# First loads split by tile, and the tokens stored inside the last MLP stage

**Trace summary.** How to read it: one execution, slowest core, us unless ns; L and a number is a source line. 1 busy time by engine, 2 the same in 40 slices (tenths; PEclk the granted TensorE clock), 3 DMA queues, 4 the chain that set the end, 5 groups by cost and what they waited for, 6 DMA issues and landing times. The chain is left out here.

```text
span 2443.0 us, 34263 instructions
## 1 busy us (share of the span) xinstructions
PE 2236.0 (92%) x11788; PEld 1615.3 (66%) x11788; DVE 1213.2 (50%) x2761; ACT 547.1 (22%) x1292; POOL 153.7 (6%) x277
## 2 busy tenths in 40 slices
PE   5999988888898999999989999888889889999997
PEld 4744776755544788888866457776554548888886
DVE  2544453366346654545444535525562575455444
ACT  2221322164113111100012204223541241110001
POOL 0010011322000000000000101113210000000000
PEclk9999898998898999999999999998988999999998
DMA  5213123535322022222122222335452211122121
GB/s 224 72 47 117 38 87 96 172 129 172 143 112 78 35 82 91 84 86 87 55 107 72 69 97 59 94 105 175 139 183 116 86 70 69 69 104 84 69 104 63
DMA packets 79676, 240.76 MB, mean 99 GB/s; under 512 B 13721, under 2 KB 56026, under 8 KB 68514
## 3 DMA queue, kind: packets, MB, share of 16 engines
q1 hardware_dynamic: 55170, 179.19, 20.9%
q0 software_dynamic: 12544, 41.96, 5.4%
q10 hardware_dynamic: 11808, 17.56, 2.1%
HBM read 226.59 MB, written 20.40 MB: 101 GB/s over the span
## 5 line engine op out<-in xcount | busy, mean ns | idle before, releaser
L347 PE MATMUL ps<-ring,hT 128*128 128x512 f32 (+5 forms) x1152 | 371.1, 550 | 12.1 <-issue 6.3
L347 PEld LDWEIGHTS ps<-ring,hT 128*128 128x128 f32 (+1 forms) x1152 | 176.5, 175 | 193.3 <-issue 177.9
L772 PE MATMUL ps<-ring 128*128 128x256 f32 x1024 | 270.9, 407 | 0.0
L2286 PE MATMUL ps<-hT,ring 128*128 128x272 f32 x1024 | 242.8, 395 | 1.8 <-DVEq L237 1.8
L2286 PEld LDWEIGHTS ps<-hT,ring 128*128 128x128 f32 x1024 | 195.7, 191 | 42.8 <-issue 1.2
L772 PEld LDWEIGHTS ps<-ring 128*128 128x128 f32 x1024 | 196.0, 202 | 29.8 <-issue 4.5
L263 POOL DMA_DIRECT2D ring<-in_cx x128 | 69.2, 540 | 1426.9 <-issue 1282.5
L2432 PE MATMUL ps<-ring,arena 128*128 128x256 f32 x640 | 148.3, 380 | 2.2 <-DVEq L237 2.2
L2432 PEld LDWEIGHTS ps<-ring,arena 128*128 128x128 f32 x640 | 121.3, 190 | 21.0 <-issue 4.6
L2286 PE MATMUL ps<-arena,ring 128*128 128x272 f32 x512 | 122.7, 393 | 3.5 <-DVE arena L2347 3.5
L347 PE MATMUL ps<-hT,ring 128*128 128x272 f32 x512 | 117.7, 392 | 0.0
(11 more groups left out here) (430 smaller groups left out, 3223.7 us busy)
## 6 DMA issues: line engine op xcount, KB each, us to landing
ring<-in_wst SPq DMA_DIRECT2D x52, 2048.0 KB, 8.0
ring<-in_cx POOLq DMA_DIRECT2D x128, 128.0 KB, 2.3
ring<-in_cx SPq DMA_DIRECT2D x128, 128.0 KB, 2.0
ring<-in_kx SPq DMA_DIRECT2D x128, 64.0 KB, 1.9
ring<-in_kx POOLq DMA_DIRECT2D x128, 64.0 KB, 2.2
ring<-in_mkv SPq DMA_DIRECT2D x4, 2048.0 KB, 7.7
out_win_s<-in_win SPq DMA_DIRECT2D x16, 508.0 KB, 7.7
ring<-in_ahead SPq DMA_DIRECT2D x3, 2048.0 KB, 7.5
```

The costliest lines, as they stand in the source:

```text
L347: ins = nc.tensor.matmul(bank[rows, 0:n], a, b, start=(m < groups), stop=(m >= len(mms) - groups))
L772: ins = nc.tensor.matmul(self.sums(k)[:, :, at:at + NC_S + 1], w, tok[:, j % 8, k], start=False, stop=(j == J - 1))
L2286: ins = nc.tensor.matmul(bank(s, m), w[:, k, :], b[:, k, :], start=(k == 0), stop=(k == 3))
```

**Starting point.**

| | us |
|---|---|
| median of three runs | 2459.3 |
| lowest and highest run | 2447.93, 2461.77 |
| span of the profiled execution | 2443.0 |
| TensorE matmul busy | 2236.0 (92%) |
| VectorE busy | 1213.2 (50%) |
| ScalarE busy | 547.1 (22%) |
| GpSimd busy | 153.7 (6%) |

**Computes.**

```python
D_MODEL, SEQ, DEPTH, DEC_BATCH, DEC_SEQ = 1024, 512, 2, 8, 4
# per layer:
#   x += W_out [NSA(h) | mLSTM(h)],  h = RMSNorm(x), one combined input projection
#   x += MemCrossAttn(RMSNorm(x), mem)
#   x += SqReLU-MLP(RMSNorm(x))
def rms_norm(x, g):
    xf = x.astype(jnp.float32)
    y = xf * lax.rsqrt(jnp.mean(xf * xf, axis=-1, keepdims=True) + EPS)
    return (y * g.astype(jnp.float32)).astype(x.dtype)
...
def sq_relu_mlp(xn, w1, w2):
    return jnp.square(jax.nn.relu(xn @ w1)) @ w2
```

**Modification.** The first block's single count becomes one semaphore for the five tables, one for each tile of `x`, and one for each of the two weights. The loads are issued tile by tile, in order of use. ScalarE waits for each tile ahead of its square, and copies the first transposed tile after the third square instead of after the fifth. The product with "qk0" waits for that weight in its own stage. The store of the tokens moves from after the loop into each layer's block: SyncE stores the tiles in three parts as `tiles_out` counts them finished, in both layers (layer 0 writes what layer 1 overwrites). `tiles_out` and the stores' semaphore are cleared with the layer's other semaphores.

```diff
@@ -193,6 +193,8 @@
         conv_st, m_st, ctp_st, cts_st, mem_st = [through_layer(f"{n}_stored") for n in
             ("conv_state", "mlstm_m", "prompt_c", "sample_c_n", "memory_kv")]
         KV_STORES, CTS_STORES = 3 + DB, MH + 1
+        qk0_in = whole("second_weight_loaded")
+        y_st, tiles_out = through_layer("tokens_stored"), through_layer("tiles_complete")
         ahead_ld, a_cleared = through_layer("weights_ahead_loaded"), through_layer("first_stages_cleared")
         met = {e: through_layer(f"{e}_stages_done") for e in ("pe", "act", "dve")}
         stages, read_at = [], {}
@@ -209,6 +211,8 @@
         def arrived(eng, n):
             if n in GATHERED:
                 eng.wait_ge(gathers_in, GATHERED.index(n) + 1)
+            elif n == "qk0":
+                eng.wait_ge(qk0_in, 16)
             else:
                 eng.wait_ge(loaded[SLOT[n]], loaded_at[n])
 
@@ -565,7 +569,7 @@
                         for part, (a, w) in enumerate(HALVES):
                             mms = [((slice(0, P), w), wt[:, k, q * P:q * P + P], hT[:, k, a:a + w]) for k in range(KT)]
                             needs.append(TT - 1)
-                            units.append((name if q == 0 and part == 0 and name not in AHEAD else None, mms, "ad"[c % 2],
+                            units.append((name if q == 0 and part == 0 else None, mms, "ad"[c % 2],
                                           copy_to(zqkT[:, c, a:a + w], w), name if q == 3 and part == 1 else None))
                         last_of[f"conv{c}"] = len(units) - 1
                 else:
@@ -2380,8 +2384,8 @@
         def mlp_out(l, used):
             HALF = 8
             m_ok = {m: sem(f"mlp2_product{m}") for m in range(1, 8)}
-            s_ok, sub_read, smp, smp_out, x_out, tiles_out = [sem(f"mlp2_{n}") for n in
-                ("sums", "operands_read", "samples", "samples_added", "tokens_added", "tiles_complete")]
+            s_ok, sub_read, smp, smp_out, x_out = [sem(f"mlp2_{n}") for n in
+                ("sums", "operands_read", "samples", "samples_added", "tokens_added")]
             freed = {m: sem(f"mlp2_product{m}_out") for m in range(1, 8)}
 
             def operands_read(g):
@@ -2567,23 +2571,30 @@
 
 
         in_norm = TileNorm("in_norm", (TP, 0, 1, 2, 3), (0, 1))
-        first, done = whole("inputs_loaded"), whole("tokens_stored")
+        tables_in, in4_in = whole("tables_loaded"), whole("first_weight_loaded")
+        tile_in = [whole(f"tile{t}_loaded") for t in range(TT)]
         with nc.Block() as block:
             @block.sync
             def _(sp):
-                sp.dma_start(pages[:, :], din["pages"]).then_inc(first, 16)
-                sp.dma_start(cst[:, :], din["consts"]).then_inc(first, 16)
-                sp.dma_start(x[:, :, :], din["x"]).then_inc(first, 16)
-                sp.dma_start(gpage[:, :], din["gather"]).then_inc(first, 16)
-                load_parameters(sp, 0, first)
-                for n in AHEAD:
-                    load_ahead(sp, 0, n, first)
-                sp.wait_ge(first, 128)
+                def load_tile(t):
+                    sp.dma_start(x[:, t, :], din["x"][:, t, :]).then_inc(tile_in[t], 16)
+                load_tile(TP)
+                sp.dma_start(cst[:, :], din["consts"]).then_inc(tables_in, 16)
+                load_parameters(sp, 0, tables_in)
+                load_tile(0)
+                sp.dma_start(pages[:, :], din["pages"]).then_inc(tables_in, 16)
+                sp.dma_start(gpage[:, :], din["gather"]).then_inc(tables_in, 16)
+                load_tile(1)
+                load_ahead(sp, 0, "in4", in4_in)
+                for t in range(2, TP):
+                    load_tile(t)
+                load_ahead(sp, 0, "qk0", qk0_in)
+                sp.wait_ge(in4_in, 16)
 
             @block.vector
             def _(dve):
 
-                dve.wait_ge(first, 128)
+                dve.wait_ge(tables_in, 80)
                 link = idx_chain(dve)
                 link(nc.vector.tensor_scalar(row[:, :], gpage[:, 0:DB], 8, -8 * POOL, ALU.mult, ALU.add))
                 link(nc.vector.tensor_tensor(row[:, :], row[:, :], gpage[:, DB:2 * DB], ALU.add))
@@ -2594,14 +2605,16 @@
 
             @block.scalar
             def _(act):
-                act.wait_ge(first, 128)
+                act.wait_ge(tables_in, 80)
                 for n in range(TT):
+                    act.wait_ge(tile_in[in_norm.order[n]], 16)
                     in_norm.square(act, n)
-                in_norm.copy_a(act, 0)
+                    if n == 2:
+                        in_norm.copy_a(act, 0)
 
             @block.tensor
             def _(pe):
-                pe.wait_ge(first, 128)
+                pe.wait_ge(tables_in, 80)
                 in_norm.turn(pe, 0)
                 in_norm.turn(pe, 1)
 
@@ -2889,9 +2902,12 @@
                     for n, after in (("qk0", "w2_5"), ("in4", "w2_6")):
                         sp.wait_ge(*read_at[after])
                         load_ahead(sp, l + 1, n, ahead_ld)
+                    for k, tiles in enumerate((slice(TP, TT), slice(0, 2), slice(2, TP))):
+                        sp.wait_ge(tiles_out, k + 1)
+                        sp.dma_start(dout["y"][:, tiles, :], x[:, tiles, :]).then_inc(y_st, 16)
                     sp.wait_ge(ahead_ld, 32)
                     for s, n in ((win_moved, DB), (kv_st, KV_STORES), (conv_st, 1), (m_st, 1), (ctp_st, 1),
-                                 (cts_st, CTS_STORES), (mem_st, 1)):
+                                 (cts_st, CTS_STORES), (mem_st, 1), (y_st, 3)):
                         sp.wait_ge(s, 16 * n)
 
                 @block.gpsimd
@@ -2942,13 +2958,6 @@
                 def _(pe):
                     for s in sems[3::4]:
                         pe.sem_clear(s)
-
-        def store_tokens():
-            with nc.Block() as block:
-                @block.sync
-                def _(sp):
-                    sp.dma_start(dout["y"], x[:, :, :]).then_inc(done, 16)
-                    sp.wait_ge(done, 16)
 
         _, first_norm = new_group()
         with nc.Fori(0, DEPTH) as l:
@@ -2985,7 +2994,6 @@
             run_layer(l)
             clear(group["sems"] + layer_sems)
 
-        store_tokens()
     return nc
```

**Forecast.** TensorE was taken to carry the kernel, busy 92% of the span, with the change acting where it stands still at both ends: 14.5 + 8 = 22.5 us off 2459.3 gives 2437 us, range 2426 to 2448.

**Outcome.** Faster: a run takes 0.78% less time than it did.

The kernel became faster: 2433.27 us, the median of seven runs (2426.52 to 2442.33), against 2448.84 for seven runs of the kernel before (2446.47 to 2464.54). The ratio is 0.9922, 95% interval 0.9897 to 0.9947; of 2448.84 that is 19.1 us less, with 13.0 and 25.2 as the bounds; the two medians themselves are 15.6 us apart. The first three runs of the kernel before, from which the prediction set out, had a median of 2459.3, 10 us above that of all seven.

A forecast was written before the change was run, and what follows sets the result against it.

The forecast's parts named there:

- The wait for all loads: Kernel start: compute waits for about 2.4 MB instead of all eight loads (7.3 MB), there near 9 us instead of 21.52.
- the transfers share the queue: Rival, both ends: tables land only near 21 us, stores delay layer ends; about 2466 us; slower by over 0.5%: chance 0.03.
- What closes the first block: Kernel start: last two squares, waiting for tiles 2 and 3 near 16 us, close it near 18; first product near 18.5.
- ScalarE's copy: First block: three squares instead of five ahead of it, 1.6 us each, so it comes near 14.5 us instead of 29.65.
- The store, said to give 7.9 us and to hide in layer 0: Kernel end: last 1 MB lands by about 2432, as the last transposes end, saving 7.9 us; layer 0's extra store hides.
- The sum, 22.5 us: Both ends of the kernel: 14.5 us at the start plus 8 at the end, off 2459.3 us.

**Why the prediction was right, and which step of it was not.**

**The main cause: the two ends of the kernel, where TensorE stood still.** At the start it waited behind a count of all eight loads, and at the end nothing ran beside the store. With the new loads and the store left behind the loop the kernel took 2439.4 us against 2450.11 (ratio 0.9949), the first product 13.4 us sooner and the end as long as before to 0.7 us. With the store moved alone it took 2441.13 (ratio 0.9955), the first product where it was, and the end, from the start of the last transposes, 4.2 us instead of 12.5. Together the profile of the whole change shows 13.2 and 8.3 us, 21.5 in all, inside the 13.0 to 25.2 us that the ratio of 0.9922 allows.

**The wait for all loads, said to go.** Right, and 0.8 us short. The prediction put the first square near 9 us by counting the 2.4 MB ahead of it, at 0.4 MB per us after 3 us of issue and latency; it came at 9.80. The last of the 7.3 MB landed at 21.2 us, so from 9.80 on the loads moved some 0.43 MB per us. At that rate the 2.4 MB leave about 4 us for issue and latency instead of 3, an estimate.

The strongest case against it was that the transfers share the queue, so that the tables would come near 21 us whatever the order; the 2466 us named for that stood without a sum. With x whole on the tables' count, 1.5 MB more ahead of the first square, that square came 3.5 us later, at 13.30. In the trace of the whole change the sample tile, tiles 0 and 1, "in4", tiles 2 and 3 and "qk0" landed at 5.0, 9.6, 10.9, 13.8, 15.0, 16.3 and 21.2 us, in the order of their issue, and a wait cost what the bytes ahead of it cost.
**What closes the first block, said to be ScalarE's last squares near 18 us.** This step failed in its mechanism and hardly in its size. The prediction had those squares wait for tiles 2 and 3, near 16 us. The tiles were there at 15.0 and 16.3, and ScalarE was done at 18.74, but what closed the block at 19.05 was a chain on the two other engines: the first transposes (14.29 to 16.23), VectorE's copy of them (16.27 to 16.96) and the second transposes (from 17.11). From the first square to the first product it took 9.85 us, where the prediction had 9.5. Of ScalarE's squares only the first lies ahead of that chain. Each set of transposes took 1.94 us. With the 1.04 us that such a set takes at a clock of 1.00 later in the kernel the chain would have ended near 17.3, ahead of ScalarE: an estimate from these rows, by which the lower clock put the chain last.

ScalarE's copy was said to come after three squares near 14.5; it came at 15.41. Three squares at the 1.6 us given for one would make 13.9, not 14.5. In the trace before the three took 5.4 us (21.52 to 26.92), as a table load of 1.28 us stands behind the first. That puts the copy at 15.2, and the rest is its wait for its half of the first transposes. With that copy put back behind the fifth square the second transposes waited 2.36 us for it, and the first product came at 21.15. So the 13.2 us at the start are 8.2 for the weights taken off the count, 3.5 for x split by tile and 1.5 for the copy; the prediction had 14.5.

**The store, said to give 7.9 us and to hide in layer 0.** Right: the end became 8.3 us shorter. Of these 0.55 is not the store, but the last transposes, which took 1.39 us instead of 1.94. In the kernel with x whole on the tables' count they took 1.94 us as before, and its end was 4.7 us instead of 12.5, 7.8 less. The last 1 MB landed in 3.9 us, less than the 5.2 taken from a load of 1168 KB, at about 2424.3, while TensorE worked until 2425.17. In layer 0 the passage to layer 1 took 7.73 us with the store moved alone and 7.79 before; in the whole change it took 8.35, and 0.48 of the 0.56 us more is the transposes at its beginning, which took 1.94 us instead of 1.46. With the new loads alone, without a store there, it took 8.20, so the longer passage is not the store's.

**The sum, 22.5 us, and the time, 2437 us.** The sum was 1 us above what the ends gave in the profile, and 3.4 above the 19.1 us of the ratio, which is within that ratio's interval. The time of 2433.27 lies in the range of 2426 to 2448, but the nearness of 2437 owes something to the base: the three runs that gave 2459.3 lay high, and 22.5 us off the median of all seven, 2448.84, is 2426.3, 6.9 us below the measured time. That the sum came within 4 us of the time is in part luck.

**Inside the layers.** The prediction had no term there, and the profiles of six kernels give it none: a layer took 1191.1 to 1202.5 us in them, whichever part of the change the kernel had, and the two layers of one execution differ by up to 9.2 us. In the profile of the whole change the slower layer has a granted clock of 0.88 in the 100 us where the faster has 0.95. Over whole executions the clock goes closely with the time. Of 21 runs of the kernel before, the shortest span is 2441.1 us at a mean granted clock of 0.956 and the longest 2463.0 at 0.944; the seven of the whole change go from 2425.0 at 0.956 to 2440.8 at 0.944. At 0.956 the change is worth 16.1 us by these, and at 0.944, which two runs before have, 19.0 and 22.2. So the gain is there at an equal clock as well. Over one layer the clock does not settle the order: with the store moved alone the slower layer has 0.96 and the faster 0.95. What lowers the clock in one pass and not in the next is not shown. With single runs nothing under some 10 us can be read from the span of this kernel, while the two ends can be read to better than 1 us.

**What to carry to other kernels.**

Read the first wait and the last store as a list of bytes: what must have landed before the first useful instruction, and what can be stored while compute still runs. A count shared by all first loads makes the first instruction wait for the last byte; a wait of its own for each, in order of use, makes it wait for its own bytes, and it shows next which engine's order is the limit. Where the times scatter by most of a per cent, as here, judge such an edit by the stretch it acts on, in the timeline, and let the timed rounds confirm only the total.

**What the runs showed of the hardware that was not expected.**

The same set of eight transposes takes 1.04 us in some places and 1.94 in others. In the profile of the change the set at 2418.26 took 1.04 us, in a stretch (2412.00 to 2423.78) with a granted clock of 1.00. At the end of the kernel before, the stretch from 2430.48 on has a clock of 0.50 and the set takes 1.94 us; in the profile of the change the stretch from 2423.78 on has 0.57 and the set takes 1.39. At the start, where TensorE had done nothing for 14.29 us, the set takes 1.94 us as well (at 14.29 and at 17.11), while the row of that stretch, 9.80 to 19.65, shows a clock of 1.00: by its length the set ran at the lower level, and the row's clock is not borne out there. The Trainium skill, page "TensorE: Matmul & The Clock Gate", section "What's actually happening", says that the array's clock is gated to 1.2 or 2.4 GHz, and that the lower is the one it starts from; the 1.94 us at the start agree with that, the 1.00 in the row does not.

The level at the end of a layer is not fixed by the code: after the same 4.48 or 4.49 us of idle TensorE the same last transposes of the kernel took 1.38 to 1.43 us in four profiles and 1.94 in the two others (the kernel before and the one with x on one count), and the end of the span moved with it, 4.2 us against 4.7 between two kernels with the same store.
